# Another order of loads, gated groups and tap stores in the first block of an eight-core decoder trunk

### What does this kernel compute?

```python
for l in range(DEPTH):                                  # DEPTH = 2
    h = rms_norm(x, norm1_g[l])
    u_a, v_a, val_b, gate_b = split(h @ w_in[l])        # 4 x 512 columns
    a_out = spatial_gating(u_a, v_a, ...)               # gelu, LayerNorm, mixing in chunks of 128
    g = val_b * sigmoid(gate_b)
    c = causal_depthwise_conv(g, conv_w[l], width=31) + conv_b[l]
    b_out = silu(layer_norm_by_group(c))                # 4 groups of 128 channels
    x = x + concat([a_out, b_out]) @ w_out[l]
    h = rms_norm(x, norm2_g[l])
    x = x + square(relu(h @ w_ff1[l])) @ w_ff2[l]       # 1024 -> 4096 -> 1024
return rms_norm(x, final_g)
```

### What was edited?

The quarters get a semaphore each; the first pair starts at once, the others when the last part of tile 0 of X has landed. In the first layer the norm of tile 1 comes right behind the first gated group, and the groups of both tiles alternate, with the tap products of groups 2 and 3 and the constants among them; each group's spread starts when both its tiles are done. The taps of layer 0 are no longer stored from the ring slots; they are built a second time and stored in the feed-forward part of layer 1 of block 0. The gated weights of both layers (`wi` columns from 1024) are not copied in block 0: block 1 loads them as float32 again and stores the copy. In block 0 the first two loads of W2 in each layer wait for the gathers, and the ring slots of taps 2 and 3 are released after the gathers instead of before them.

```diff
+    def saved_in(k):
+        name, r0, c0 = k
+        return 1 if name == "wi" and c0 >= 1024 else 0
-    def fill_weight(nb, name, dram, r0, c0, slot):
+    def fill_weight(nb, name, dram, r0, c0, after, slot):
-        if nb == 0:
+        if nb <= saved_in(k):
...
-                 writes=wkey(slot), dma=f"w{slot}")
+                 reads=after, writes=wkey(slot), dma=f"w{slot}")
...
-    def fill_quarter(dram, r0, c0, slot, q):
+    def fill_quarter(dram, r0, c0, slot, q, after):
-             writes=wkey(slot, q), dma=f"w{slot}")
+             reads=after, writes=wkey(slot, q), dma=f"q{slot}_{q}")
...
-    def stage_taps():
+    def stage_taps(l):
...
-            steps += tap_steps(4 + gi, flat, keys)
+            steps += tap_steps(4 * l + gi, flat, keys, l == 1)
...
-        return ring.request(partial(fill_weight, nb, name, dram, r0, c0), partial(save_weight, k) if nb == 0 else None)
+        return ring.request(partial(fill_weight, nb, name, dram, r0, c0, after),
+                            partial(save_weight, k) if nb == saved_in(k) else None)
...
-                    fill_quarter(w_in, 0, c2 * 512, ring.slot(fids[("wi", c2)]), q)
+                    fill_quarter(w_in, 0, c2 * 512, ring.slot(fids[("wi", c2)]), q, [("X", 7, 0)] if q else [])
-            fids[("tap", gi)] = ring.request(partial(fill_taps, nb, l, gi), partial(save_taps, l * 4 + gi) if nb == 0 and l == 0 else None)
+            fids[("tap", gi)] = ring.request(partial(fill_taps, nb, l, gi))
...
+            gathered = [("MIX", 4 + gi, 0) for gi in range(4)] if nb == 0 and q == 0 else []
...
-                fids[("w2", q, og)] = ask(nb, "w2", w_ff2, l * DFF + q * 1024, og * 512)
+                fids[("w2", q, og)] = ask(nb, "w2", w_ff2, l * DFF + q * 1024, og * 512,
+                                          gathered)
...
-    carry = bt[2] + bt[3] + sq_steps(1, xsrc, x2v) + ss_n(1, x2v) + h_steps(1, xsrc, O_G1, 0)
+    carry = sq_steps(1, xsrc, x2v) + ss_n(1, x2v) + h_steps(1, xsrc, O_G1, 0)
...
+        if i == 0:
+            glu1 = glu_steps(l, 1, fids)
+            run(g0[:1] + carry + g0[1:2] + bt[2][:3] + glu1[:1])
+            spread_out(0)
+            run(bt[2][3:] + glu1[1:2])
+            spread_out(1)
+            spread_in(0)
+            run(g0[2:3] + bt[3][:3] + glu1[2:3])
+            spread_out(2)
+            spread_in(1)
+            run(g0[3:] + bt[3][3:])
+            late_consts()
+            run(glu1[3:])
+            spread_out(3)
+            spread_in(2)
+            spread_in(3)
...
-        if i == 0:
-            for c2 in (2, 3):
-                save_weight(("wi", 0, c2 * 512), ring.slot(fids[("wi", c2)]))
-            late_consts()
+        else:
+            add_consts()
...
+        held_taps = (2, 3) if nb == 0 else ()
         for gi in range(4):
-            ring.release(fids[("tap", gi)])
+            if gi not in held_taps:
+                ring.release(fids[("tap", gi)])
...
+        for gi in held_taps:
+            ring.release(fids[("tap", gi)])
...
-            if i == 0:
-                st_l1 = stage_taps() if q == 0 else st_l1
-                carry = st_l1[q * 8:(q + 1) * 8]
+            if i < 2:
+                staged = stage_taps(1 - i) if q == 0 else staged
+                n = -(-len(staged) // 3)
+                carry += staged[q * n:(q + 1) * n]
```

More of the change, by code:

```diff
@@ L342, in fill_taps, with tap_steps @@
                  reads=[("TAPD", lg)], writes=wkey(slot), dma=f"t{gi}")
-    def tap_steps(lg, flat, keys):
+    def tap_steps(lg, flat, keys, last=True):
         def spread_mul(out, taps, n):
@@ L350, in tap_steps @@
         r0 = lg * PH
-        steps = [partial(P.op, "dve", spread_mul(TP8[:, r0:r0 + PH, :], TAPS[:, r0:r0 + PH, QS * PH:NS], PH),
-                         reads=[("TAPS", lg // 4), "MASK"], writes=[("TP8", lg // 4, lg % 4)])]
+        steps = []
+        if last:
+            steps = [partial(P.op, "dve", spread_mul(TP8[:, r0:r0 + PH, :], TAPS[:, r0:r0 + PH, QS * PH:NS], PH),
+                             reads=[("TAPS", lg // 4), "MASK"], writes=[("TP8", lg // 4, lg % 4)])]
         for a in range(PH):
@@ L364, in stage_taps, with ask @@
         for gi in range(4):
-            steps += tap_steps(4 + gi, flat, keys)
-            steps.append(partial(P.op, "sp", partial(nc.sync.dma_start, out=tapd[4 + gi], in_=flat),
-                                 reads=keys, writes=[("TAPD", 4 + gi)], dma="tg"))
-        return steps
[L370 to L374, removed]
+            steps += tap_steps(4 * l + gi, flat, keys, l == 1)
+            steps.append(partial(P.op, "sp", partial(nc.sync.dma_start, out=tapd[4 * l + gi], in_=flat),
+                                 reads=keys, writes=[("TAPD", 4 * l + gi)], dma="tg"))
+        return steps
+    def ask(nb, name, dram, r0, c0, after=()):
         k = (name, r0, c0)
-        return ring.request(partial(fill_weight, nb, name, dram, r0, c0), partial(save_weight, k) if nb == 0 else None)
+        return ring.request(partial(fill_weight, nb, name, dram, r0, c0, after),
+                            partial(save_weight, k) if nb == saved_in(k) else None)
     def mm_group(b, pairs, out_ap=None, reads=()):
@@ L809, in late_consts, with add_consts @@
              reads=["PV", ("PS", 6)], writes=["CBC"])
+    def add_consts():
         for hf in range(2):
@@ L833, in build_program @@
         g0 = glu_steps(l, 0, fids)
-        if len(carry) == 9:
+        if i == 0:
[14 more added lines that the diff above has]
+            spread_in(3)
+        elif len(carry) == 9:
             run(g0[:1] + carry[:1] + g0[1:2] + carry[1:5] + g0[2:3] + carry[5:] + g0[3:])
@@ L837, in build_program @@
             merge(g0, carry)
[L838 to L845, removed]
-        if i == 0:
-            for c2 in (2, 3):
-                save_weight(("wi", 0, c2 * 512), ring.slot(fids[("wi", c2)]))
-            late_consts()
+        if i > 0:
+            glu1 = glu_steps(l, 1, fids)
+            seq = []
+            for gi in range(4):
+                seq += [glu1[gi], partial(spread_out, gi)]
+                if gi > 0:
+                    seq.append(partial(spread_in, gi - 1))
+            seq.append(partial(spread_in, 3))
+            run(seq)
+        else:
+            add_consts()
         run(reload)
```

### What does the profiler show before the change?

How to read it: one execution, slowest core, us unless ns; L and a number is a source line. 1 busy time by engine, 2 the same in 40 slices (tenths; PEclk the granted TensorE clock), 3 DMA queues, 4 the chain that set the end, 5 groups by cost and what they waited for, 6 DMA issues and landing times.

```text
span 2824.4 us, 39976 instructions; the slowest of 8 cores (2805.0 to 2824.4 us)
## 1 busy us (share of the span) xinstructions
PE 2703.5 (96%) x13157; PEld 1281.3 (45%) x13157; DVE 1382.8 (49%) x2347; ACT 891.2 (32%) x1433; POOL 121.3 (4%) x197
## 2 busy tenths in 40 slices
PE   5889998899999999999998999999999999999998
PEld 2534445344454444544444444444445444454443
DVE  5555445443565434553455533464455644455434
ACT  2431134312453113431244222352233521244113
POOL 2100000000000000000000000000000000000000
PEclk9999999899999999999999999999999999999999
DMA  8999959883471121522156221332227422242201
GB/s 162 226 164 204 199 121 159 218 204 105 150 254 75 67 83 64 176 90 90 42 201 205 75 75 60 135 124 101 76 69 242 151 75 75 75 160 78 77 31 60
DMA packets 151094, 352.95 MB, mean 125 GB/s; under 512 B 16624, under 2 KB 92528, under 8 KB 123632
## 3 DMA queue, kind: packets, MB, share of 16 engines
q0 software_dynamic: 71216, 185.09, 25.7%
q1 hardware_dynamic: 79680, 165.32, 18.1%
HBM read 308.16 MB, written 88.34 MB: 140 GB/s over the span
## 4 chain that ended last, share of the span: by engine, by line
PE 82%; ACT 6%; DMA 5%; DVE 4%; issue 3%; ACTq 0%; SPq 0%; DVEq 0%; POOL 0%; POOLq 0%
PE ps L138 82%; DMA gad<-GP 2%; ACT L138 2%; DMA W<-w_in 1%; ACT GP L138 1%; DMA GP<-spd 1%; ACT U L138 1%; ACT RT L138 1%; DVE MIX L138 1%; DMA MIX<-gad 1%; DVE H L138 1%; DVE X L138 1%; DVE F L138 0%; DVE NSD L138 0%; DVE SIG L138 0%
## 5 line engine op out<-in xcount | busy, mean ns | idle before, releaser
L138 PE MATMUL ps<-H,W 128*128 128x512 bf16 x5632 | 1239.4, 380 | 17.9 <-DMA W<-w_in 11.9
L138 PE MATMUL ps<-F,W 128*128 128x512 bf16 x4096 | 893.3, 379 | 4.8 <-DVE F L138 3.5
L138 PEld LDWEIGHTS ps<-H,W 128*128 128x128 bf16 x5632 | 552.2, 98 | 689.2 <-issue 33.7
L138 DVE TENSOR_TENSOR X<-ps,X 128x512 f32<-128x512 f32 x640 | 435.7, 690 | 623.3 <-PE ps L138 623.2
L138 PEld LDWEIGHTS ps<-F,W 128*128 128x128 bf16 x4096 | 400.6, 98 | 490.0 <-issue 11.3
L138 ACT ACTIVATE SIG<-ps 128x512 f32<-128x512 f32 x320 | 191.2, 598 | 987.7 <-PE ps L138 963.3
L138 DVE TENSOR_TENSOR F<-ps,SIG 128x512 bf16<-128x512 f32 x256 | 176.9, 691 | 258.1 <-ACT SIG L138 252.4
L138 DVE TENSOR_TENSOR F<-ps,RT 128x512 bf16<-128x512 f32 x256 | 176.9, 691 | 214.0 <-ACT RT L138 201.7
L138 ACT ACTIVATE RT<-ps 128x512 f32<-128x512 f32 (+1 forms) x280 | 162.3, 580 | 359.4 <-PE ps L138 355.5
L138 PE MATMUL ps<-MIX,W 128*128 128x512 bf16 x1024 | 238.7, 395 | 32.4 <-DMA MIX<-gad 23.6
L138 PEld LDWEIGHTS ps<-MIX,W 128*128 128x128 bf16 x1024 | 102.7, 101 | 164.5 <-issue 54.4
(11 more groups left out here) (80 smaller groups left out, 958.5 us busy)
## 6 DMA issues: line engine op xcount, KB each, us to landing
W<-wsc POOLq DMA_DIRECT2D x132, 1024.0 KB, 5.5
wsc<-W SPq DMA_DIRECT2D x44, 1024.0 KB, 15.4
W<-w_ff POOLq DMA_DIRECT2D x32, 1024.0 KB, 25.6
W<-tapd SPq DMA_DIRECT2D x28, 1024.0 KB, 8.6
X<-xT SPq DMA_DIRECT2D x64, 256.0 KB, 12.4
outT<-X SPq DMA_DIRECT2D x16, 1024.0 KB, 4.7
MIX<-xT SPq DMA_DIRECT2D x48, 256.0 KB, 3.8
spd<-MIX SPq DMA_DIRECT2D x32, 256.0 KB, 2.2
```

The source lines that it names most:

```text
L138: ins = fn()
```

### What were the times without the change?

| what | value |
|---|---|
| median of three runs | 2834.24 us (2833.18 to 2839.81) |
| the profiled execution | 2825.5 us |
| its span on the slowest core | 2824.4 us (other cores 2805.0 to 2824.4 us) |
| TensorE busy | 2703.5 us (96%) |
| VectorE busy | 1382.8 us (49%) |
| ScalarE busy | 891.2 us (32%) |
| DMA read from and written to HBM | 308.16 MB and 88.34 MB |

### What was expected?

TensorE, 96% busy, was taken to set the time, so only its standstill or lower clock could be won; 8 + 14 - 2 = 20 us gave 2,814 us, 8 times in 10 between 2,798 and 2,829.

### Faster or slower?

The edit saved 0.8% of the run time.

The changed kernel takes 0.992 of the time of the kernel before, with a 95% interval of 0.9896 to 0.9945: of 2834.24 us, 16 to 30 us less. Executions in which one die ran at a clearly lower clock are left out of this and of every later ratio (here two of the changed kernel's four, 2998.9 and 3297.0 us; the other two took 2812.4 and 2815.8 us). The profiled executions took 2825.5 us before and 2812.4 us after; the span of the slowest core fell from 2824.4 to 2811.4 us. The shares of the engines are as before (TensorE 96%, VectorE 50%, ScalarE 32%).

The account below looks back on a forecast made before the run.

Parts of the forecast that it names:

- 8 + 14 - 2: Convolution start 8 us earlier, 14 us less waiting for the gathers, 2 us taken back for added work: 20 us in sum.
- The start of the convolution: Block 0's front: the convolution starts 8 us earlier, mainly since each landed weight quarter feeds both tiles.
- land only a little sooner: First gated groups: quarters no longer wait for one another, but DMA is 0.85 to 1.03 busy, so little is won.
- the count of what stands between the groups: Gated groups: tile 2's squares and norm ahead of the second group and VectorE's tap products between groups count against the gain.
- The gather: Both layers of the first block: about 14 of 23.6 us waiting goes, with six stores moved and W2 loads held.
- The payback in layer 1: Feed-forward stretches: new tap stores in layer 1 and two weights loaded once more take 2 us back.
- the likeness drawn to layer 0: Feed-forward stretches: TensorE was busy 188.7 of 190 us beside the same work, so the added work was put at 2 us.
- The way to a slower time: Held W2 loads arrive after the first feed-forward half: 15 us waiting per layer, half the gain gone, near 2,854 us; slower 0.09.

### Why the prediction came out

**The main cause.** The kernel became 0.8% faster (ratio 0.992, 0.9896 to 0.9945) because the first W2 loads of each layer of block 0 wait for the gather of the convolution result, where before they ran beside it. TensorE had stood 23.6 us for that gather in the two layers on the profiled core (18.8 us on average of four cores); after, it stands for it nowhere. With this hold alone put into the kernel before, the output products, which need the gather, fell by 14.4 and 10.4 us and the kernel took 0.988 of its time (0.978 to 0.997); with the hold alone taken out of the changed kernel, nothing of the gain was left (0.9991, 0.9951 to 1.0031): there the rest of the change won 6.7 us in the output products and lost 8.9 us in the feed-forward part of layer 1. The prediction, 20 us less by a sum of 8 + 14 - 2, had the freed gather as its largest term and was right in direction and in the total, but its three terms were each off, and the misses cancelled in part. That the total came so close is luck.

**The start of the convolution, 8 us taken, 2.8 us measured** (77.7 to 74.9 us, mean of four cores). The weights of the first gated groups come in quarters, and the prediction said that these would land only a little sooner. The first pair did not: it releases TensorE at 25.0 to 27.2 us, before at 24.9 to 25.5 us. The wait for the second pair, 2.5 to 4.4 us, went. The gain was to come from feeding both tiles of 512 positions with each quarter, and the step that failed was the count of what stands between the groups: it had VectorE's tap products and left out the constants (`late_consts` in the diff). They were put ahead of the last group, TensorE stopped 4.75 us for a sum that VectorE reached late, and the last 16 products took 5.73 us, at 0.36 us each where a full clock shows 0.22 us. With the last group put ahead of the constants the convolution started at 70.2 us, 7.5 us earlier than before the change.

**The gather, 14 of 23.6 us taken, 27.0 us measured** (15.9 and 11.1 us in the output products). This term was mis-sized downward, for two reasons. All of the wait went, 18.8 us on average of the four cores. And where TensorE no longer stopped, it kept its clock, which the prediction had left out of the term: in the output products it was busy for 8.2 us less with the same work, at a granted clock of 0.95 to 1.00 where it had been 0.79 to 0.87. The prediction named both the six stores taken out and the held loads and did not say which would do it. The loads did: without the hold the rest of the change, the six stores taken out among it, was worth 5.4 us in layer 0 and 1.3 us in layer 1, and with the hold in place the four tap stores put back cost 1.1 us. The Trainium skill says, in "DMA: Bandwidth & Descriptors", section "Issuing engines are not separate DMA queues", that transfers from different issuing engines end up on the same 16 DMA engines and interleave. The trace agrees: the gather is issued by SyncE and the loads by GpSimd, and with the hold as the only difference the second pair of gather transfers took 10 to 13 us instead of 15 to 19 us from its write to DRAM to the issue of its load back, and the load back landed in 2.9 us instead of 8.7 us.

**The payback in layer 1, 2 us taken, 8.3 us measured** (232.3 to 240.6 us). The taps of layer 0 are built a second time and stored in layer 1's feed-forward part. The step that failed was the likeness drawn to layer 0, where such products and stores left TensorE busy 188.7 of 190 us. The work is much the same, the cut is not: in layer 1 VectorE waits 9.5 to 11.2 us for a store of 1 MB ahead of the last result that TensorE needs, and TensorE stops 5.5 to 7.2 us; in layer 0 VectorE waits 6.9 to 8.0 us for such a store, but all results of that stretch of W1 products are through before. With the same products and stores cut so that no product follows a store in its quarter of the feed-forward part, the stage took 232.2 us, with the two weights loaded once more still in it, so these cost nothing there; with the store merely issued 6.9 us earlier against the products around it, it still took 239.9 us. The Trainium skill calls VectorE's queue strict first-in, first-out ("TensorE: Matmul & The Clock Gate", section "Architectural detail: the array is 16× 32×32, not 1× 128×128"); the trace agrees, since the result that TensorE needed started 1.1 us behind the product that had waited.

**The way to a slower time,** W2 loads that come too late for the feed-forward part, did not happen. In layer 0 four loads went out together at 133.5 us, TensorE waited for none of them, and the feed-forward part up to the next convolution took 256.1 us before and 256.5 us after. In layer 1 TensorE waited for no weights either; its products with W1 took 29.3 us before and after, and the loss behind them is the one above.

**What stays open.** The stages of the traced executions add up to 17 us, the timed runs to 16 to 30 us. What the four cores lost in the two stretches of convolution and gating (0.9 and 1.5 us) was not followed up. Single executions differ by several us behind block 0, where the change added 1.6 us on average, and the traced execution of the kernel before was itself 8.7 us under its median.

### What carries over to other kernels?

When an engine waits for a small transfer, look at what bulk loads are in flight beside it: loads that are needed only some 50 us later (here issued at 133.5 us and first used at 189 us) can wait until the small one has landed, and this cost no time here even with the DMA engines 0.94 busy from 160 to 350 us. When side work is spread over an engine that works in order, look at each step that waits for a transfer, and put nothing behind it that the bounding engine needs; here that cost 8.3 us, and the side work by itself nothing. Where two parts of a change are meant for the same wait, try each alone: here one gave 24.8 us of the 27.0 us by itself, and the other won some 1 us beside it and lost 8 us elsewhere.

### What was not expected of the hardware?

A store of 1 MB that started into full DMA engines held VectorE for 9.3 to 11.2 us on the first four cores, issued 2 us behind the start of the W2 products or some 5 us ahead of it. How long the second pair of gather writes, 256 KB each, took until the load back could be issued went with all that was in flight beside them: 15.5 to 19.2 us beside weight loads and stores, 13.3 to 15.3 us beside the loads without the six stores, 10.2 to 12.6 us beside the stores without the loads, 7.6 to 8.4 us beside four of the six stores without the loads, 2.4 to 5.6 us with neither. The landing of the load back went with the weight loads and hardly with these stores: 5.8 to 10.0 us beside the loads, 2.8 to 3.9 us without them. A stop of TensorE of 4.75 us was paid again in part behind it: 16 products took 5.73 us, 3.6 us at the full clock.
